# A hybrid decoder trunk on eight cores: whole-width layers, a query-by-key softmax and ready-turned cache pages

### What does this kernel compute?

```python
def pool_mix(u_ext, pos, w_grp, scale):
    ...
    for g, w in enumerate(POOL_WINDOWS):
        ...
        groups.append((end[..., c0:c1] - start) / cnt - cur[..., c0:c1])
    pooled = jnp.stack(groups, axis=2)
    mixed = jnp.einsum('btgc,gcd->btgd', pooled, w_grp.astype(jnp.float32))
    ...

def mla_attend(q_lat, q_rope, ckv, krope, qpos, kpos):
    s = (jnp.einsum('bthc,bsc->bhts', q_lat, ckv).astype(jnp.float32)
         + jnp.einsum('bthr,bsr->bhts', q_rope, krope).astype(jnp.float32)) * MLA_SCALE
    mask = kpos[None, :] <= qpos[:, None]
    s = jnp.where(mask[None, None], s, -1e30)
    p = jax.nn.softmax(s, axis=-1).astype(ckv.dtype)
    return jnp.einsum('bhts,bsc->bthc', p, ckv)

    # trunk, one layer
    mixed = jnp.concatenate([tok * jax.nn.silu(gate_t), mem_o * jax.nn.silu(gate_m)], axis=-1)
    x = x + mixed @ w_out[l]
```

### What was edited?

The kernel is written anew around the same reference.

- All 2064 columns (2048 prompt, 16 sample) go through a layer together, in chunks of 412 or 416. The residual stream stays in SBUF in fp32. Inputs, weights and cache are laid out by the host so that each load is one contiguous piece per partition.
- In an A layer the group's pooling weights are first multiplied into the input weights, values are made token-major, and the trailing-window mean minus self is one product with a banded matrix of 143 columns.
- After layer 1 keys and values of every head are made from the latent once and kept in DRAM; queries too. Attention goes by units of 128 queries and up to 2048 keys, queries on partitions: scores by two products over a key stretch (128 and 64 rows of content), a mask product on the diagonal block, a maximum along the keys by VectorE straight from PSUM, the exponential with its sum on ScalarE, a normalising multiply, transposes of 128x128 by TensorE, and one value product per key block for two units together. Before, this was six products per key block.
- The page cache holds each page turned and unturned (576 numbers a row). Three of four tiles of pages are gathered once during the layers before attention, cast to bf16 and stored to a scratch in DRAM, from which both B layers load them; every fourth is gathered in each B layer. Samples go four pages of each of the four sequences at a time, each sequence in its own 32 rows of the result, with a running maximum.
- Roots and reciprocals of the norms become Ln and Exp on ScalarE, SiLU becomes Tanh.

The order of the attention units, and the page steps that replace the old ones:

```diff
-    def samples(j):
...
-            def turned(g):
-                info[g, 't'] = claim('ckvTs', rot('ckvTs', 2))
-                add('pageT', j=j, b=b, g=g, pg=info[g], t=info[g, 't'], ps=claim('psB', 0, 2))
-
-            def scores(g):
-                info[g, 'p'] = claim('pTs', rot('pTs', 2))
-                add('pageS', j=j, b=b, g=g, t=info[g, 't'], p=info[g, 'p'], ps=bank())
-
-            def values(g, acc):
-                add('pageV', j=j, b=b, g=g, pg=info[g], p=info[g, 'p'], acc=acc)
-            for g in range(3):
-                gather(g)
-            turned(0)
...
+    def attention(l, j):
...
+        def pgload(i):
+            s = i % 6
+            c = claim('pg', s) if s < 4 else claim('wsl', s - 4)
+            tiles[i] = c
+            add('pgload', j=j, i=i, pg=c)
...
+        def S(i):
+            h, qb = units[i]
+            npair = 1 if qb < 8 else 2
+            pairs = [rot('pair', 2) for _ in range(npair)]
+            banks = [fixed(2 * p + k) for p in pairs for k in range(2)]
+            st[i] = dict(P=claim('P', i % 2))
+            q = qc[h * 4 + qb // 4]
+            add('S', j=j, i=i, h=h, qb=qb, banks=banks, pairs=pairs, p=st[i]['P'], kv=kvc[h], qn=q[0], qr=q[1])
+
...
+        def V(pr):
+            h, qb = units[2 * pr]
+            add('V', j=j, l=l, pr=pr, h=h, qb=qb, pt=st['PT', pr], kv=kvc[h], ps=fixed(6))
+        ss = {}
+
+        def sample(i):
+            k, part = i // 4, i % 4
+            if part == 0:
+                ss['s'] = fixed(7)
+                add('pS', j=j, k=k, ps=ss['s'], pg=[tiles[4 * k + b] for b in range(4)])
+            elif part == 1:
+                add('pT', j=j, k=k, ps=fixed(7))
+            elif part == 2:
+                add('pO', j=j, k=k, ps=fixed(7), pg=[tiles[4 * k + b] for b in range(4)])
+                for b in range(4):
+                    t = 4 * k + 6 + b
+                    if t < NTILES:
+                        pgload(t)
+        S(0)
+        for i in range(128):
+            add('N', j=j, i=i, qb=units[i][1])
+            if i + 1 < 128:
+                S(i + 1)
+            if i % 4 == 0:
+                sample(i)
+            if i % 2 == 0 and i > 0:
+                V(i // 2 - 1)
+            Tt(i)
+            if i % 4 == 0:
+                add('pX', j=j, k=i // 4, ps=ss['s'])
+            elif i % 4 in (1, 2):
+                sample(i)
+            if i % 16 == 2 and 1 <= i // 16 < 7:
+                kvload(i // 16 + 1)
+            if i % 4 == 2:
+                n = i // 4
+                if n + 2 < 32:
```

The gathers:

```diff
+    def movers(skip=False):
+        if not mover['on']:
+            return
+        store_moved()
+        mover['loads'] += 1
+        if skip:
+            return
+        target = min(len(MOVED), -(-len(MOVED) * mover['loads'] // TOTAL_LOADS))
+        while mover['next'] < target:
+            n = mover['next']
+            mover[n] = claim('pg', n % 4)
+            add('gather', i=MOVED[n], pg=mover[n])
+            mover['next'] += 1
...
+        def gather(c, i):
+            for g in range(4):
+                col = (i % 4) * 128 + (i // 4) * 4 + g
+                po.indirect_dma_start(out=pg_ap(c)[:, g * ROW:(g + 1) * ROW], out_offset=None, in_=cache_d[:, :],
+                                      in_offset=bass.IndirectOffsetOnAxis(idx[:, col:col + 1], 0)
+                                      ).then_inc(*mark('d_%s%d' % (c.buf, c.s), fullkey(c), by=16))
...
+            elif k == 'pgload' and not moved(u['i']):
+                c = u['pg']
+                for v in frees(c):
+                    w.wait_ge(*v)
+                gather(c, u['i'])
```

The page products on TensorE:

```diff
+            elif k == 'pS':
+                c = u['ps']
+                for v in frees(c):
+                    w.wait_ge(*v)
+                for b in range(4):
+                    w.wait_ge(*full(u['pg'][b]))
+                for i in range(3):
+                    for b in range(4):
+                        t4 = pg4(u['pg'][b])
+                        o = bank(c)[32 * b:32 * b + 32, :]
+                        if i < 2:
+                            ins = pe.matmul(o, QL[:, i, b, :], t4[:, :, i * 128:(i + 1) * 128], start=(i == 0), stop=False, tile_position=(0, 32 * b))
+                        else:
+                            for r in range(2):
+                                ins = pe.matmul(o.rearrange("p (g k) -> p g k", k=128)[:, :, 64 * r:64 * r + 64], QR2[:, r, b, :], t4[:, :, 256:320],
+                                                start=False, stop=(r == 1), tile_position=(0, 32 * b))
+                ins.then_inc(*mark('pe_page', fullkey(c)))
...
+            elif k == 'pO':
+                c = u['ps']
+                w.wait_ge(*at('PTs', u['j'], u['k']))
+                for v in frees(c):
+                    w.wait_ge(*v)
+                for i in range(4):
+                    for b in range(4):
+                        ins = pe.matmul(bank(c)[32 * b:32 * b + 32, 0:256], PTs[:, i, 32 * b:32 * b + 32], pg4(u['pg'][b])[:, i, 320:576],
+                                        start=(i == 0), stop=(i == 3), tile_position=(0, 32 * b))
+                ins.then_inc(*mark('pe_page', fullkey(c), *[freekey(x) for x in u['pg']]))
...
-            elif k == 'pageT':
...
-                    pg = u['pg'][kk]
-                    w.wait_ge(*full(pg))
-                    for cc in range(2):
-                        pe.transpose(psB[:, (kk * 2 + cc) * 128:(kk * 2 + cc + 1) * 128], pgb[:, pg.s, 1 + cc * 128:1 + (cc + 1) * 128], identb[:])
...
-            elif k == 'pageS':
...
-                for kk in range(2):
-                    sl = t.s * 2 + kk
-                    ins = product(bank(c)[:, kk * 32:(kk + 1) * 32], [(ckvTs[:, sl, 0, :], QLs[:, 0, b, :, :]), (ckvTs[:, sl, 1, :], QLs[:, 1, b, :, :]),
-                                                                      (krTs[:, sl, :], QRs[:, b, :, :])])
-                ins.then_inc(*mark('pe_page', fullkey(c), freekey(t), ('qs_pe', j)))
-            elif k == 'pageV':
...
-                        w.wait_ge(*v)
-                for kk in range(2):
-                    pe.matmul(bank(a)[0:32, 0:257], pTs[:, p.s * 2 + kk, :], pgb[:, u['pg'][kk].s, 0:257], start=(u['g'] == 0 and kk == 0), stop=False
-                              ).then_inc(*mark('pe_page', freekey(p), freekey(u['pg'][kk])))
```

Scores, transposes and values of the prompt on TensorE:

```diff
             elif k == 'S':
...
-                product(bank(c)[:, cs:512], [(ckvT[:, 0, i * 128:(i + 1) * 128], qlT[:, 0, cs:512]),
-                                             (ckvT[:, 1, i * 128:(i + 1) * 128], qlT[:, 1, cs:512]),
-                                             (krT[:, i * 128:(i + 1) * 128], qrT[:, cs:512])]
-                        ).then_inc(*mark('pe_main', fullkey(c), ('S_pe', hf, j, h, c0)))
...
+                qa, qr_ = qnr[:, u['qn'].s, q0:q0 + 128], qrr[:, u['qr'].s, q0:q0 + 128]
+                keys = []
+                if qb % 4 == 3:
+                    keys = [freekey(u['qn']), freekey(u['qr'])]
+                for b in range(2 * len(u['pairs'])):
+                    c = u['banks'][b]
+                    for v in frees(c):
+                        w.wait_ge(*v)
+                    n = min(512, kt - b * 512)
+                    if n <= 0:
+                        continue
+                    diag = kt <= (b + 1) * 512
+                    pe.matmul(bank(c)[:, 0:n], qa, KT[:, 0, b * 512:b * 512 + n], start=True, stop=False)
+                    ins = pe.matmul(bank(c)[:, 0:n], qr_, kr2[:, b * 512:b * 512 + n], start=False, stop=not diag)
+                    if diag:
...
+            elif k == 'T':
...
+                w.wait_ge(*at('pn', u['j'], i))
+                for a, c in enumerate(u['ps']):
+                    for v in frees(c):
+                        w.wait_ge(*v)
+                    n = min(8, qb + 1 - a * 8)
+                    for t in range(n):
+                        kt = a * 8 + t
+                        ins = pe.transpose(bankb(c)[:, t * 128:(t + 1) * 128], Pb[:, i % 2, kt * 128:(kt + 1) * 128], identb[:])
+                    ins.then_inc(*mark('pe_attn', fullkey(c), freekey(u['p'])))
             elif k == 'V':
-                p, i, cs, a = u['p'], u['i'], u['cs'], u['acc']
-                w.wait_ge(*full(p))
-                if u['first']:
-                    for v in frees(a[0]) + frees(a[1]) + frees(a[2]):
-                        w.wait_ge(*v)
-                pe.matmul(bank(a[0])[:, cs:512], cnat[:, i, 0:128], pT[:, p.s, cs:512], start=u['first'], stop=u['final'])
-                pe.matmul(bank(a[1])[:, cs:512], cnat[:, i, 128:256], pT[:, p.s, cs:512], start=u['first'], stop=u['final'])
-                pe.matmul(bank(a[2])[:, cs:512], onesb[:], pT[:, p.s, cs:512], start=u['first'], stop=u['final']
-                          ).then_inc(*mark('pe_main', fullkey(a[0]), fullkey(a[1]), fullkey(a[2]), freekey(p)))
```

(193 more changed lines are left out.)

2397 lines of the change are left out of this document (1155 added, 1242 removed).

### What did one profiled run look like?

One profiled execution on the slowest core, in us unless ns is written; L12 is line 12 of the kernel. 1 busy time (PEld: TensorE's weight loads), 2 busy tenths in 40 slices (PEclk: granted clock), 3 DMA queues, 4 the chain that ended last, 5 costly groups with the idle time before them and its releaser, 6 DMA issues.

```text
span 5961.0 us, 59832 instructions; the slowest of 8 cores (5899.8 to 5961.0 us)
## 1 busy us (share of the span) xinstructions
PE 4112.8 (69%) x19610; PEld 1718.3 (29%) x19610; DVE 1718.4 (29%) x2811; ACT 1544.2 (26%) x3212; POOL 1335.7 (22%) x1495
## 2 busy tenths in 40 slices
PE   4666666666666556553777788888758777788885
PEld 2222222222223223221333333333323333333333
DVE  1444443333332443343221211111222221211112
ACT  1323223323331322311222222222123323222221
POOL 1000010101000001002333333443134333343430
PEclk7878777877777677775766766666768766766776
DMA  8232221122114204134332332333353233332333
GB/s 143 30 44 29 39 24 12 16 34 19 12 11 90 34 16 54 23 61 46 37 36 32 38 35 34 38 38 38 52 53 39 33 34 37 35 43 31 38 37 66
DMA packets 467927, 232.59 MB, mean 39 GB/s; under 512 B 211268, under 2 KB 455764, under 8 KB 467626
## 3 DMA queue, kind: packets, MB, share of 16 engines
q0 software_dynamic: 448576, 191.26, 28.4%
q1 hardware_dynamic: 19058, 37.50, 1.9%
HBM read 404.29 MB, written 15.90 MB: 70 GB/s over the span
## 4 chain that ended last, share of the span: by engine, by line
PE 56%; DVE 16%; DMA 9%; issue 9%; ACT 6%; POOL 3%; DVEq 0%; another core or an unknown queue 0%; SPq 0%; ACTq 0%; POOLq 0%
PE psF L715 36%; DVE s_rden L1383 4%; DMA s_pgb<-cache,s_idx 4%; PE psF L959 3%; PE psF L1001 3%; PE psB L978 3%; DVE s_rden L1506 3%; PE psB L979 3%; PE psF L961 2%; PE psF L960 2%; DMA s_wsl<-winb 2%; POOL s_pgb L704 2%; ACT L1197 1%; POOL s_wsl L651 1%; DVE s_olT L1511 1%
## 5 line engine op out<-in xcount | busy, mean ns | idle before, releaser
L704 POOL DMA_INDIRECT s_pgb<-cache,s_idx x1024 | 965.7, 943 | 1656.2 <-PE psF L1001 1406.0
L1522 DVE COPY s_ckvTs<-psB 128x512 bf16<-128x512 bf16 x512 | 217.3, 424 | 1658.7 <-PE psB L979 1425.8
L715 PE MATMUL psF<-s_hT,s_wsl 128*128 128x512 bf16 (+1 forms) x2160 | 454.5, 360 | 176.0 <-DVE s_hT L1302 59.6
L715 PE MATMUL psF<-s_qlT,s_ckvT 128*128 128x512 bf16 (+3 forms) x1280 | 423.3, 420 | 76.8 <-DVE s_mixT L1389 61.1
L1197 ACT ACTIVATE s_pT<-psF 128x512 bf16<-128x512 f32 (+3 forms) x640 | 333.5, 532 | 506.1 <-PE psF L715 471.5
L1205 ACT COPY s_krTs<-psB 64x256 bf16<-64x256 bf16 x512 | 186.9, 365 | 1046.3 <-PE psF L715 683.6
L959 PE MATMUL psF<-s_pT,s_cnat 128*128 128x512 bf16 (+3 forms) x640 | 283.1, 442 | 224.5 <-ACT s_pT L1197 116.4
L978 PE MATMUL psB<-s_identb,s_pgb 128*128 128x128 bf16 x2048 | 349.5, 264 | 118.6 <-DMA s_pgb<-cache,s_idx 82.6
L715 PE MATMUL psF<-s_hT,s_wmem 128*128 128x512 bf16 (+1 forms) x1280 | 341.9, 422 | 96.0 <-DVE s_mixT L1389 45.9
L715 PE MATMUL psF<-s_cqn,s_wsl 128*64 128x512 bf16 (+3 forms) x720 | 253.8, 506 | 169.6 <-DMA s_wsl<-winb 154.0
L715 PE MATMUL psF<-s_mixT,s_wsl 128*128 128x512 bf16 (+1 forms) x1920 | 354.7, 345 | 8.9 <-DMA s_wsl<-wout 8.9
(11 more groups left out here) (204 smaller groups left out, 5072.2 us busy)
## 6 DMA issues: line engine op xcount, KB each, us to landing
s_wsl<-wout POOLq DMA_DIRECT2D x32, 768.0 KB, 7.5
s_wsl<-wina POOLq DMA_DIRECT2D x32, 512.0 KB, 9.2
s_pgb<-cache,s_idx POOLq DMA_INDIRECT x1024
s_wsl<-winb POOLq DMA_DIRECT2D x48, 256.0 KB, 4.8
s_wmem<-wina POOLq DMA_DIRECT2D x32, 256.0 KB, 7.1
s_tokbuf<-x SPq DMA_DIRECT2D x16, 512.0 KB, 4.3
s_wmem<-winb POOLq DMA_DIRECT2D x32, 256.0 KB, 5.5
y<-s_tokbuf SPq DMA_DIRECT2D x16, 512.0 KB, 2.6
```

The source lines that it names most:

```text
L704: po.indirect_dma_start(out=pgb[:, c.s, 1:321], out_offset=None, in_=cache_d[:, :], in_offset=bass.IndirectOffsetOnAxis(idx[:, col:col + 1 ...
L715: ins = pe.matmul(out, a, b, start=(first and i == 0), stop=(final and i == len(pairs) - 1))
L1522: dve.tensor_copy(out=ckvTs[:, t.s * 2:t.s * 2 + 2, :, :], in_=psB[:, 0:512].rearrange("p (k c s) -> p k c s", c=2, s=128)).then_inc(*mark ...
```

### How long did it take before?

| | before |
|---|---|
| time, median of 2 runs | 5983.64 us (5936.2 to 6031.08) |
| span of the profiled execution, slowest core | 5961.0 us |
| mean granted TensorE clock, core 1 | 0.723 of full speed |
| PE busy | 4112.8 us (69%) |
| DVE busy | 1718.4 us (29%) |
| ACT busy | 1544.2 us (26%) |
| POOL busy | 1335.7 us (22%) |
| software DMA queue | 448576 packets, 191.26 MB, 28.4% of 16 engines |

### What was predicted before the run?

The prediction took TensorE to bound the kernel. Pages 480 us, prompt attention 810 us and the rest 1770 us gave some 3070 us busy; with 580 us idle the forecast was 3650 us, range 3200 to 4250 us.

### Faster or slower?

Change in run time: -35.4%.

The new kernel takes 3836.85 us (median of 2 runs, 3832.79 to 3840.91) against 5983.64 us. The ratio is 0.646, with a 95% interval of 0.6428 to 0.6493, so it is faster by 35%. One execution of a variant, in which one die showed a lower granted clock (2229.09 us beside 2072.32 us), is left out of all that follows.

A forecast was written before the change was run, and what follows sets the result against it.

The forecast's parts named there:

- TensorE's busy time was put at 3070 us: Whole new kernel: TensorE's busy time falls from 4112.8 us to some 3070 us.
- The pages were put at 480 us: Cached page products on TensorE: 1050 us for 1024 pages become 480 us for 64 steps, removing 570 us.
- prompt attention at 810 us: Prompt attention products on TensorE: six per key block become four, 810 instead of 1180 us, 370 us less.
- the rest at 1770 us: TensorE's remaining work outside pages and prompt attention: about 1880 us falls to 1770 us.
- the price of 21 products of 512 columns in a row: New page steps: 16 pages take as many columns as 21 products of 512, at 0.36 us each.
- 0.36 us per 512 columns: Price of TensorE products in page steps and prompt attention: 0.39 us from the old profile, 0.36 us allowing for overlap.
- scaled by 0.8 for such overlap: Old kernel's page products: rows overlap, so scaling by about 0.8 meets the engine's total, 1050 us for 1024 pages.
- columns were to fall by 6%: Remaining TensorE work: absorbed queries and latent outputs go, keys and values per head come, 6% fewer columns.
- The idle time was put at 580 us: TensorE's idle time in the whole kernel: 1848 us before, 580 us after.
- page loads that outlast short units: New attention: at few keys a unit is shorter than its group's page loads; no separate size given.
- That TensorE waits for reciprocals: Old kernel: TensorE waits for reciprocals of 3.36 us, cited from its profile; these go in the new kernel.
- The way to the slower side: Prompt maximum from PSUM costs 6.6 ns a column, VectorE about 1900 us, kernel some 6200 us; slower by over 2%: 0.02.

### Why was the prediction right, and where two of its terms were wrong?

The main cause of the measured outcome is that TensorE has much less to do, for the cached pages above all. Its busy time fell by 1721 of the 2129 us by which the profiled span fell, and its idle time by 409 us. Runs that left the parts out in turn, pages first and then prompt attention, show where (us, by difference):

| part | TensorE busy | TensorE idle | time |
|---|---|---|---|
| cached pages | 1222 to 209 | 156 to 491 | 1363 to 703 |
| prompt attention | 1077 to 652 | 434 to 410 | 1511 to 1061 |
| all the rest | 1814 to 1532 | 1258 to 539 | 3073 to 2072 |

By time the ordinary work of the layers gained most, 1001 us, because there TensorE stood far less; pages gained 660 us and prompt attention 450 us. The pages took seven products each before and 2304 for all 1024 pages after, since they come turned already and the four sequences run side by side; part of this was paid back in waits for page data.

The prediction said 3650 us with a range of 3200 to 4250 us, and 3836.85 us was measured, 5% above. The direction held for the reasons that it gave, cheaper pages and cheaper prompt attention. That the total fell so near is in part luck: TensorE's busy time was put 678 us too high and its idle time 860 us too low, and the two errors made up for each other.

- TensorE's busy time was put at 3070 us and came out at 2392.1 us. The pages were put at 480 us and added 209 us; prompt attention at 810 us and added 652 us; the rest at 1770 us and was 1532 us.
- For the pages the step that failed is the price of 21 products of 512 columns in a row, 7.6 us for 16 pages. The rows of these products add up to 264.8 us for 64 such steps, 4.1 us each. The products of the four sequences run side by side: 344 score products of 589 ns were busy for 63.3 us. The Trainium skill, "TensorE: Matmul & The Clock Gate", Part 3: Packing small matmuls, says that small products whose outputs lie in distinct groups of 32 partitions run at the same time; the trace agrees, eight of 512 columns took 1.05 us.
- For prompt attention the price was 0.36 us per 512 columns, from a row of products whose ends overlap with those of others. The pages of the old kernel were scaled by 0.8 for such overlap, this price only from 0.39 to 0.36; by 0.8 it is 0.31, and 652 us for 1.15 million columns are 0.29.
- For the rest, columns were to fall by 6%. With pages and prompt attention left out on both sides, the records hold 3.14 and 3.03 million columns, 3% fewer, or 5% with the latent output product of the old kernel, which is left out there; so the columns were counted well. The slowest core's granted clock was 0.755 and 0.853. An estimate from these, with busy time going with the 3% of columns and against the clock, is some 1555 us, near the 1532 us. The sum had no term for a higher clock.
- The idle time was put at 580 us without a working, 1268 us less than before. It came out at 1439.6 us, 409 us less, and this is the term that was most wrong. Of it 404.4 us are waits for page data. The prediction named page loads that outlast short units, without a number; the trace shows the round: value product done, four gathers issued 1.2 us apart, landing about 7 us after the last. With the tiles of attention read again instead of loaded, the kernel took 3469.5 us, and the attention stages of one core 539 and 547 us instead of 781 and 772 us. Without any page they took 538 and 540 us. Further waits are for the normalised memory probabilities (232.9 us) and between maximum, exponential and transpose of prompt attention (233.6 us in two lines).
- Pages were to gain 570 us and prompt attention 370 us; 660 and 450 us were measured. Both have the right order, but the 570 us were busy time alone: pages gained 1013 us of it and lost 335 us in idle time.
- The rest was to gain 110 us of busy time, and had no number of its own for the idle time. It gained 1001 us, 719 us of it idle time. With the wide reciprocals of the kernel before made cheap, its ordinary work fell from 3073.1 to 2835.9 us, and with the shifted adds of the pooling gone too to 2711.0 us. So 362 of the 1001 us are behind VectorE. The remaining 639 us, among them waits for weights, for the exponentials of the memory attention and for the first loads, stay open; they were not isolated.
- That TensorE waits for reciprocals is not what the cited row shows: there VectorE waits for TensorE before them, 261.9 us. TensorE's own waits behind reciprocals in the whole kernel before were 305.9 us for the normalised latent outputs and 124.0 us for the memory attention's product, so the point holds all the same.
- The way to the slower side, a maximum as dear as a reciprocal, did not happen: 1.19 ns a column against 6.6 ns. By its own figures its VectorE time is some 1850 us, not 1900.

In these runs the clock rose when waits went. In the attention stages the same products ran at a granted clock of 0.75 and 0.76 with the page waits and at 0.92 and 0.89 without, between the levels of 1.2 and 2.4 GHz. In the ordinary work of the kernel before, the slowest core went from 0.755 to 0.783 as VectorE's long work was taken away. The Trainium skill, "TensorE: Matmul & The Clock Gate", Part 1: The HAM clock gate, says that the throttled state is the default and that activity releases it; these runs agree. A wait of TensorE so cost more than its own length: in the two stages, busy time fell by 99 us with the waits, from 842 to 742 us.

### What carries over to other kernels?

Count the products, but price them from a row in which they run as they will in the new kernel: products side by side in their own rows of the result cost far less than in a row, here 209 us where 480 us were put. Then price the work that TensorE waits for: here about 3% fewer columns in the ordinary layers went with 33% less time. Take reciprocals and long chains of adds over whole tiles off the path between two products. Where data come by gathers issued only when a tile is freed, look at the round from the last use to the landing: here the waits for such data made the attention stages over 40% longer. A buffer more, or an earlier issue, would be the first thing to try; neither was tried here.

### What did the runs show of the hardware?

- A reciprocal of 128x512 fp32 took 3358 ns on VectorE, a minimum with a constant over 128x512 from PSUM 692 ns, a maximum along 128x512 from PSUM 681 ns and along 128x1024 1220 ns.
- Products of 32 stationary columns, 512 moving columns and four different groups of 32 result rows overlap: eight were done in 1.05 us at a granted clock of 0.50. One took 609 ns (median) with the page waits and 389 ns in the run that read its tiles again.
- Leaving out the page loads and the waits for them, with all products kept, raised the granted clock of a stage from about 0.76 to about 0.90.
